# Halved column tiles in the front stages, seven-slot weight units and smaller loads near the end of a streamed encoder step

## The chip, the cores and the metric

The kernel runs on all 8 cores of one Trainium2 chip (two dies of four cores, 0 to 3 and 4 to 7). Each core works by itself on 64 tokens of one sequence and reads the whole set of weights from the chip's memory; no core waits for another inside the kernel. The metric is the device time of the slowest core in microseconds (us), as the median of the runs shown.

## What is computed

One layer of an encoder for 64 tokens a core, in fp32, D = 2048 features:

```
n  = rmsnorm(h);  z = n @ w_in -> q | k, v | u | g_a | g_b     # stages Q, KV, U, GA, GB
A  = windowed attention(q, k, v) with sinks
B  = (trailing means of u, minus u) per group @ pool_group_w   # stage B, four groups of 256 x 256
h += (sigmoid(g_a) * (A @ w_branch_a) + sigmoid(g_b) * (B*scale @ w_branch_b)) @ w_out   # WA, WB, OUT
h += relu(rmsnorm(h) @ w_up)^2 @ w_down                        # UP, DOWN: D_FF = 8192
h += sigmoid(rmsnorm(h) @ w_ple_gate) * rmsnorm(p @ w_ple_proj)  # GATE, P
y  = rmsnorm(h)
```

## The kernel before

The weights lie in the chip's memory as one stream, in the order in which TensorE uses them (`ORDER`): P, Q and KV, GA and U mixed, GB, B, WA and WB in turn, OUT, UP, DOWN, GATE. A panel is 512 output columns of one stage (the last GATE panels are narrower). A block is 128 rows of a panel, and two blocks of 512 columns are one slot of 1024 columns, 128 partitions x 4 KB, 0.524 MB. There are 462 slots. DOWN is slots 302 to 429, GATE the last 32.

SyncE (`load(n)`, L318) issues the loads one after another into a ring of 28 slots in SBUF. Load n may start once TensorE has finished the slots whose place it takes: it waits for the semaphore `used`, which TensorE raises at the end of each slot. The list `LOADS` gives the sizes: loads of 3 and 4 slots in turn up to slot 126, loads of 7 slots up to slot 441, then 4, 3, 3, 2, 2, 2 and five of one slot. A load has one semaphore, and TensorE's first product out of it waits until the whole load has landed. In memory the stream is cut into units of 21 slots (`UNIT`), and a unit is stored as 128 rows, one for each partition, so that the pieces which one load brings to neighbouring partitions lie 84 KB apart.

TensorE (`products`, `side_job`) has 64 tokens only, half of its 128 columns, so in most stages it runs two products side by side: block k with the first half of the array into the upper half of an accumulator (L408), block k+1 into the lower half (L409). ScalarE copies the accumulator to SBUF (`evacuate`, L545, 512 columns). A side job on TensorE then multiplies four chunks by the matrix `pair`, two identities on top of each other, which adds the two halves and turns the result so that features lie on partitions (L488). In the wide GATE panels (`halved`) it is done otherwise: both halves of the array take the same block k, one the first half of its columns, the other the second (L388), the accumulator holds finished sums, ScalarE copies 256 columns, and two transposes by the identity turn them (L484). KV and U use all 128 columns (L393).

Engines other than TensorE and SyncE have little to do: VectorE multiplies, adds residuals and makes the sums of squares of the norms (L704: two equal reductions for each OUT and DOWN panel, next to each other in `sums`), from which the side job `N` (L431, L433) makes the norm factor in the middle of the products, four slots after the last OUT or DOWN panel. The order of products and side jobs on TensorE is fixed by `JOBS_AFTER`.

Of the kernel before, what the change touches and what calls it, by code (L numbers as in the profile page):

```python
# [5 lines left out]
ALU = mybir.AluOpType  # L6
# [26 lines left out]
PER_PAIR = KA // NPAIR  # L33
QUAD = 4 * T
PANEL = 512
UNIT = 21504
SLOT = 1024

GATE_PANELS = ((0, 512), (512, 512), (1024, 512), (1536, 256), (1792, 128), (1920, 128))
# [42 lines left out]


SMALL_FIRST = 126
TAIL = {-21: 4, -17: 3, -14: 3, -11: 2, -9: 2, -7: 2}
LOADS = []
while not LOADS or LOADS[-1][1] < COLUMNS:
    _begin = LOADS[-1][1] if LOADS else 0
    _at = _begin // SLOT
    if _at < SMALL_FIRST:  # L90
        _n = 4 if _at % 7 else 3
    elif _at < SLOTS - 21:
        _n = 7
    else:
        _n = TAIL.get(_at - SLOTS, 1)
    LOADS.append((_begin, _begin + _n * SLOT))
# [6 lines left out]
def load_with(column):  # L103

    return sum(begin <= column for begin, _ in LOADS) - 1
# [19 lines left out]
def columns(panel):  # L125
    return GATE_PANELS[panel[1]][1] if panel[0] == "GATE" else PANEL


def halved(panel):

    return panel[0] == "GATE" and columns(panel) > P


def span(job):
# [70 lines left out]
def encoder_step(nc, x, p_in, gains_in, consts, cache, hist, weights, y, kv_out, pool_out):  # L205
    ctx = ExitStack()
    with ctx:
# [87 lines left out]
        def landing(n):  # L295

            return raw_in[n % LOAD_SEMS], 16 * (n // LOAD_SEMS + 1)
# [34 lines left out]
        def _(pe):  # L332
            seen = {}

            def need(s, v):
                if seen.get(id(s), 0) < v:
                    pe.wait_ge(s, v)
                    seen[id(s)] = v
# [36 lines left out]
            def products(slot):  # L375
                blocks, i, at = BLOCKS[slot], 0, slot * SLOT
                while i < len(blocks):
                    stage, j, k, col, cols = blocks[i]
                    n, depth = ACC[stage, j], DEPTH[stage]
                    if k % depth == 0 and col == 0 and n >= ACCS:  # L380
                        pe.wait_ge(evacuated, n - ACCS + 1)
                    side_by_side = stage not in WIDE and not halved((stage, j))
                    need(*landing(load_with(at + (1 + side_by_side) * cols - 1)))
                    w = raw[:, at % RING:at % RING + cols]
                    if halved((stage, j)):

                        for rows, half in ((slice(0, T), 0), (slice(T, P), cols // 2)):
                            mm = nc.tensor.matmul(acc[n % ACCS][rows, 0:cols // 2], stationary(stage, j, k), w[:, half:half + cols // 2],  # L388
                                                  start=k == 0, stop=k == depth - 1)
                        i, at = i + 1, at + cols  # L390
                        continue
                    if not side_by_side:
                        mm = nc.tensor.matmul(acc[n % ACCS][:, :], stationary(stage, j, k), w, start=k == 0, stop=k == depth - 1)  # L393
                        i, at = i + 1, at + cols
                        continue
                    if (stage, j) == LAST_GATE and k >= KD - TURNED:
                        if k == KD - TURNED:
                            pe.wait_ge(side_taken[JOB[LAST_GATE] % SIDES], JOB[LAST_GATE] // SIDES)
                            pe.wait_ge(turned, 1)
                        mm = nc.tensor.matmul(bank(LAST_GATE)[:, 0:T], w, st_a[:, k * T:(k + 1) * T], start=k == KD - TURNED,  # L400
                                              stop=False)
                        i, at = i + 1, at + cols
                        continue

                    tiled = depth - TURNED if (stage, j) == LAST_GATE else depth
                    first, last = k % depth == 0, k % depth == tiled - 2
                    w2 = raw[:, at % RING + cols:at % RING + 2 * cols]
                    nc.tensor.matmul(acc[n % ACCS][0:T, col:col + cols], stationary(stage, j, k), w, start=first, stop=last)  # L408
                    mm = nc.tensor.matmul(acc[n % ACCS][T:P, col:col + cols], stationary(stage, j, k + 1), w2,  # L409
                                          start=first, stop=last)  # L410
                    if (stage, j) == LAST_GATE and last:
                        mm.then_inc(tiled_done, 1)
                    i, at = i + 2, at + 2 * cols
                mm.then_inc(used, 1)

            def side_job(job):
# [9 lines left out]
                    pe.wait_ge(e_summed, 1)  # L426
                    mm = nc.tensor.matmul(out[:, 0:T], ones[:, :], e_sum[:, :], start=True, stop=True)
                elif name == "N":
                    pe.wait_ge(h_summed, 4 * job[1] + 4)
                    for j in range(4):  # L430
                        mm = nc.tensor.matmul(out[:, 0:1], sums[:, j * P:(j + 1) * P], ones[:, 0:1], start=j == 0, stop=j == 3)  # L431
                    for j in range(4 * job[1]):
                        mm = nc.tensor.matmul(out[:, 1:1 + T], ones[:, :], sums[:, j * P:j * P + T], start=j == 0, stop=j == 3)  # L433
                elif name == "NF":
                    pe.wait_ge(h_summed, 8 + 2 * GATES - 3)
                    nc.tensor.matmul(out[:, 0:T], ones[:, :], sums[:, 0:T], start=True, stop=False)
                    pe.wait_ge(gate_sq, GATES)
                    for c in range(span(LAST_GATE)[0], KD):
# [35 lines left out]
                else:  # L474
# [4 lines left out]
                    if halved(job):  # L479

                        half = span(job)[1] // 2
                        for c in range(half):
                            two = out[:, 0:2 * half * T].rearrange("p (r c t) -> p r c t", r=2, t=T)[:, :, c, :]
                            mm = nc.tensor.transpose(two, z_of(n)[:, c * P:(c + 1) * P], const(C_IDENT, P))  # L484
                        mm.then_inc(side_ready, 1)
                        return
# [132 lines left out]
        def _(dve):  # L619
# [13 lines left out]
            def consume(job):  # L633
# [62 lines left out]
                elif name in ("OUT", "DOWN"):  # L696
# [3 lines left out]
                    dve.wait_ge(*taken(job))  # L700
                    nc.vector.tensor_tensor(quad3(to, j), quad3(h, j), gains(c0, 4 * j, 4), ALU.mult).then_inc(h_gain, 1)
                    dve.wait_ge(h_sq, n + 1)
                    for i in range(2):
                        ins = nc.vector.tensor_reduce(sums[:, j * P + i * T:j * P + (i + 1) * T],  # L704
                                                      chunks(sq, 4 * j, 4).rearrange("p c t -> p t c"), AX.X, ALU.add)
                    ins.then_inc(h_summed, 1)
                elif name == "UP":
                    if j == 0:
                        dve.wait_ge(out_small, 32)
# [3 lines left out]
                elif name == "GATE":  # L713
# [11 lines left out]
                    if j < GATES - 1:  # L725
                        dve.wait_ge(gate_sq, j + 1)
                        nc.vector.tensor_reduce(sums[:, j * T:(j + 1) * T], chunks(sq, first, n).rearrange("p c t -> p t c"),
                                                AX.X, ALU.add).then_inc(h_summed, 1)
                        if j:
                            dve.wait_ge(h_summed, 8 + 2 * j)  # L730
                            nc.vector.tensor_tensor(sums[:, 0:T], sums[:, 0:T], sums[:, j * T:(j + 1) * T],
                                                    ALU.add).then_inc(h_summed, 1)

# [139 lines left out]
```

## Time and profile before

| | |
|---|---|
| Median of 3 runs | 735.67 us (732.62 to 739.2) |
| Profiled execution | 739.1 us, span of its slowest core (core 4) 737.3 us |
| Spans of the cores | 728.5 to 730.7 us on cores 0 to 3, 734.6 to 737.3 us on cores 4 to 7 |
| Granted clock of TensorE, median of a die | 0.870 and 0.860 |
| Busy, core 4 | TensorE 602.2 us (82%), VectorE 67.5 us, ScalarE 70.3 us, GpSimd 9.4 us |
| Moved | 245.07 MB at a mean of 332 GB/s |

Shares are of the span of core 4. The profiled execution took 1.8 us more than the span of its slowest core, which is what lies around the program's instructions. Stretches are given in us from the start of a core's span.

### The profile page before, as it was taken

The page shows a single profiled execution, that of the slowest core. Times are in us where ns is not written, and L with a number is a line of the kernel's source. Part 1 is how long each engine was busy: PE and PEld are TensorE (multiplying, and loading weights), DVE is VectorE, ACT ScalarE, POOL GpSimd, SP SyncE. Part 2 cuts the span into 40 slices and gives each one's busy share as a digit, 9 for nine tenths or more (in the row PEclk, how much of TensorE's full clock was granted, in tenths as well). Part 3 has the DMA queues.
Part 4 walks back from the last instruction along what each step waited for, and adds up shares of the span by engine and source line. Part 5 has one row for each costly group of instructions (what it writes and reads, how often), then busy time and mean ns, then how long its engine had stood idle before and what let it go on. Part 6 is the DMA issues. An engine that isn't in the chain of part 4 may idle for free.

```text
span 737.3 us, 5726 instructions; the slowest of 8 cores (728.5 to 737.3 us)
## 1 busy us (share of the span) xinstructions
PE 602.2 (82%) x2543; PEld 236.6 (32%) x2543; DVE 67.5 (9%) x156; ACT 70.3 (10%) x136; POOL 9.4 (1%) x14
## 2 busy tenths in 40 slices
PE   1399999998978878786977889798778768778996
PEld 0244444444423323322322323232122222222565
DVE  0420300000001111100000000000010010100224
ACT  1121221011100001100100001000000000000012
POOL 0010000000000000000000000000000000000001
PEclk9579999998979998889878877767797897877687
DMA  8999999999999999999999999999999999999991
GB/s 252 342 334 342 335 336 345 335 338 340 340 346 342 346 341 334 344 346 338 338 348 342 348 337 344 345 340 344 338 346 338 350 334 352 341 349 342 334 335 74
DMA packets 14569, 245.07 MB, mean 332 GB/s; under 512 B 1776, under 2 KB 1904, under 8 KB 3408
## 3 DMA queue, kind: packets, MB, share of 16 engines
q1 hardware_dynamic: 13680, 242.82, 96.5%
q10 hardware_dynamic: 864, 1.89, 0.9%
q8 instruction: 20, 0.33, 0.2%
q14 instruction: 5, 0.04, 0.0%
HBM read 243.85 MB, written 0.85 MB: 332 GB/s over the span
## 4 chain that ended last, share of the span: by engine, by line
DMA 61%; PE 37%; DVE 1%; issue 0%; ACT 0%; ACTq 0%; DVEq 0%; POOL 0%
DMA raw<-in_weights 57%; PE acc L408 21%; PE acc L393 6%; PE acc L388 4%; DMA con<-in_consts 4%; PE side L488 3%; PE side L458 1%; PE acc L409 0%; PE side L431 0%; PE side L449 0%; PE side L484 0%; ACT att L580 0%; PE side L433 0%; PE side L464 0%; PE side L473 0%
## 5 line engine op out<-in xcount | busy, mean ns | idle before, releaser
L408 PE MATMUL acc<-raw,hid 128*64 128x512 f32 x256 | 147.4, 737 | 43.4 <-DMA raw<-in_weights 43.4
L408 PE MATMUL acc<-raw,st_a 128*64 128x512 f32 x256 | 145.1, 720 | 34.6 <-DMA raw<-in_weights 34.4
L409 PE MATMUL acc<-raw,hid 128*64 128x512 f32 x256 | 147.4, 738 | 0.0
L409 PE MATMUL acc<-raw,st_a 128*64 128x512 f32 x256 | 145.3, 720 | 0.0
L408 PEld LDWEIGHTS acc<-raw,hid 128*64 128x64 f32 x256 | 40.4, 165 | 144.9 <-issue 84.5
L408 PE MATMUL acc<-raw,x_st 128*64 128x512 f32 x160 | 80.5, 646 | 0.7 <-DMA raw<-in_weights 0.7
L409 PE MATMUL acc<-raw,x_st 128*64 128x512 f32 x160 | 80.5, 646 | 0.0
L408 PEld LDWEIGHTS acc<-raw,st_a 128*64 128x64 f32 x256 | 38.2, 160 | 124.0 <-issue 86.8
L488 PEld LDWEIGHTS side<-pair,z 128*128 128x128 f32 x388 | 56.8, 224 | 60.5 <-issue 60.5
L488 PE MATMUL side<-pair,z 128*128 128x64 f32 x388 | 63.2, 314 | 14.3 <-POOL pair L502 12.4
L408 PE MATMUL acc<-raw,st_b 128*64 128x512 f32 (+1 forms) x94 | 39.0, 565 | 10.5 <-DMA raw<-in_weights 10.5
L393 PE MATMUL acc<-raw,x_st 128*128 128x512 f32 x96 | 43.1, 598 | 0.0
L545 ACT ACTIVATE z<-acc,fac 128x512 f32<-128x512 f32 (+2 forms) x32 | 20.4, 637 | 220.5 <-PE acc L409 198.4
L409 PEld LDWEIGHTS acc<-raw,hid 128*64 128x64 f32 x256 | 40.4, 165 | 0.0
L545 ACT ACTIVATE z<-acc 128x512 f32<-128x512 f32 x22 | 13.1, 597 | 284.8 <-PE acc L409 284.8
L409 PE MATMUL acc<-raw,st_b 128*64 128x512 f32 (+1 forms) x94 | 39.0, 565 | 0.0
L409 PEld LDWEIGHTS acc<-raw,st_a 128*64 128x64 f32 x256 | 38.2, 160 | 0.0
L408 PEld LDWEIGHTS acc<-raw,x_st 128*64 128x64 f32 x160 | 21.3, 146 | 41.7 <-issue 39.0
L388 PE MATMUL acc<-raw,st_b 128*64 128x256 f32 (+1 forms) x256 | 32.1, 418 | 0.0
L408 PE MATMUL acc<-raw,b_st 128*64 128x512 f32 x32 | 19.7, 737 | 7.9 <-DMA raw<-in_weights 7.9
L393 PEld LDWEIGHTS acc<-raw,x_st 128*128 128x128 f32 x96 | 17.6, 190 | 21.9 <-issue 21.9
L712 DVE TENSOR_TENSOR hid<-act_of 128x256 f32<-128x256 f32 x16 | 6.8, 425 | 189.5 <-ACT act_of L589 189.5
(117 smaller groups left out, 299.9 us busy)
## 6 DMA issues: line engine op xcount, KB each, us to landing
raw<-in_weights SPq DMA_DIRECT2D x45, 3584.0 KB, 34.5
raw<-in_weights SPq DMA_DIRECT2D x19, 2048.0 KB, 24.1
raw<-in_weights SPq DMA_DIRECT2D x20, 1536.0 KB, 24.1
raw<-in_weights SPq DMA_DIRECT2D x3, 1024.0 KB, 32.7
raw<-in_weights SPq DMA_DIRECT2D x5, 512.0 KB, 30.9
xt<-in_x ACTq DMA_DIRECT2D x2, 512.0 KB, 17.0
out_y<-sig SPq DMA_DIRECT2D x2, 256.0 KB, 2.4
con<-in_consts ACTq DMA_DIRECT2D x1, 256.0 KB, 26.8
```

The lines of the kernel that those rows point to most:

```text
L388: mm = nc.tensor.matmul(acc[n % ACCS][rows, 0:cols // 2], stationary(stage, j, k), w[:, half:half + cols // 2], start=k == 0, stop=k == de ...
L393: mm = nc.tensor.matmul(acc[n % ACCS][:, :], stationary(stage, j, k), w, start=k == 0, stop=k == depth - 1)
L408: nc.tensor.matmul(acc[n % ACCS][0:T, col:col + cols], stationary(stage, j, k), w, start=first, stop=last)
L409: mm = nc.tensor.matmul(acc[n % ACCS][T:P, col:col + cols], stationary(stage, j, k + 1), w2, start=first, stop=last)
L458: mm = nc.tensor.matmul(out[rows, i * KEYS:(i + 1) * KEYS], q[rows, c * T:(c + 1) * T], kt[rows, p * KEYS:(p + 1) * KEYS], start=True, sto ...
L488: mm = nc.tensor.matmul(out[:, c * T:(c + 1) * T], z_of(n)[:, c * P:(c + 1) * P], pair[:, :], start=job != LAST_GATE, stop=True)
L545: nc.scalar.activation(z_of(n)[:, 0:cols], acc[n % ACCS][:, 0:cols], ACT.Copy, scale=scale).then_inc(evacuated, 1)
L712: nc.vector.tensor_tensor(quad(hid, j), of, of, ALU.mult).then_inc(hid_ready, 1)
```

## The change

Four things change.

- `halved` now also holds for the P, Q, GA, GB and B panels: their products take halves of columns in the way of the wide GATE panels, ScalarE copies 256 columns, and two transposes take the place of four products with `pair`. B gets a branch of its own, since its four blocks of 256 columns belong to two groups.
- `UNIT` is 7 slots in place of 21: a load of seven slots is now one whole unit, and the pieces that a load brings to neighbouring partitions lie 28 KB apart.
- In slots 406 to 440 the five loads of 7 slots become ten of 3 and 4, and the next two change places (3, 4 for 4, 3). There are 97 loads in place of 92.
- The sums of squares for the norm after OUT and DOWN are reduced once a panel and added up on VectorE. The side job N then multiplies once (and, after DOWN, twice) in place of four (and eight) times.

```diff
-UNIT = 21504
+UNIT = 7 * 1024
...
-TAIL = {-21: 4, -17: 3, -14: 3, -11: 2, -9: 2, -7: 2}
+TAIL = {-14: 3, -11: 2, -9: 2, -7: 2}
...
-    if _at < SMALL_FIRST:
+    if _at < SMALL_FIRST or SLOTS - 56 <= _at < SLOTS - 14:
         _n = 4 if _at % 7 else 3
-    elif _at < SLOTS - 21:
+    elif _at < SLOTS - 56:
         _n = 7
...
-    return panel[0] == "GATE" and columns(panel) > P
+    return panel[0] in ("P", "Q", "GA", "GB", "B", "GATE") and columns(panel) > P
...
-                    if k % depth == 0 and col == 0 and n >= ACCS:
+                    if (k == 0 or stage == "B") and n >= ACCS:
                         pe.wait_ge(evacuated, n - ACCS + 1)
-                    side_by_side = stage not in WIDE and not halved((stage, j))
-                    need(*landing(load_with(at + (1 + side_by_side) * cols - 1)))
+                    taken_at_once = 4 if stage == "B" else 1 if stage in WIDE or halved((stage, j)) else 2
+                    need(*landing(load_with(at + taken_at_once * cols - 1)))
                     w = raw[:, at % RING:at % RING + cols]
+                    if stage == "B":
+
+                        for c in range(2):
+                            for rows, g in ((slice(0, T), 0), (slice(T, P), 1)):
+                                from_ = at % RING + (2 * g + c) * cols
+                                mm = nc.tensor.matmul(acc[n % ACCS][rows, 0:cols], stationary(stage, j, k + 2 * g + c),
+                                                      raw[:, from_:from_ + cols], start=c == 0, stop=c == 1)
+                        i, at = i + 4, at + 4 * cols
+                        continue
...
-                    pe.wait_ge(h_summed, 4 * job[1] + 4)
-                    for j in range(4):
-                        mm = nc.tensor.matmul(out[:, 0:1], sums[:, j * P:(j + 1) * P], ones[:, 0:1], start=j == 0, stop=j == 3)
-                    for j in range(4 * job[1]):
-                        mm = nc.tensor.matmul(out[:, 1:1 + T], ones[:, :], sums[:, j * P:j * P + T], start=j == 0, stop=j == 3)
+                    pe.wait_ge(h_summed, 7 * job[1] + 7)
+                    for rows in (slice(0, T), slice(T, P)):
+                        mm = nc.tensor.matmul(out[rows, 0:1], sums[:, 0:T], ones[:, 0:1], start=True, stop=True)
+                    if job[1]:
+                        mm = nc.tensor.matmul(out[:, 1:1 + T], ones[:, :], sums[:, 0:T], start=True, stop=True)
...
                     if halved(job):
 
                         half = span(job)[1] // 2
+                        need(con_in, 16)
...
-                    for i in range(2):
-                        ins = nc.vector.tensor_reduce(sums[:, j * P + i * T:j * P + (i + 1) * T],
-                                                      chunks(sq, 4 * j, 4).rearrange("p c t -> p t c"), AX.X, ALU.add)
-                    ins.then_inc(h_summed, 1)
+                    nc.vector.tensor_reduce(sums[:, j * T:(j + 1) * T], chunks(sq, 4 * j, 4).rearrange("p c t -> p t c"), AX.X,
+                                            ALU.add).then_inc(h_summed, 1)
+                    if j:
+                        dve.wait_ge(h_summed, (0 if name == "OUT" else 7) + 2 * j)
+                        nc.vector.tensor_tensor(sums[:, 0:T], sums[:, 0:T], sums[:, j * T:(j + 1) * T], ALU.add).then_inc(h_summed, 1)
```

SyncE's queue from the last load of four slots in the front on, before (3072, 4096 and 7168 columns are 3, 4 and 7 slots; `used` is TensorE's count of finished slots):

```order
37 L318 DMA raw<-in_weights 128x4096 [waits used]
38 L318 DMA raw<-in_weights 128x7168 [waits used] x45
39 L318 DMA raw<-in_weights 128x4096 [waits used]
40 L318 DMA raw<-in_weights 128x3072 [waits used] x2
41 L318 DMA raw<-in_weights 128x2048 [waits used] x3
42 L318 DMA raw<-in_weights 128x1024 [waits used] x5
```

The same place of the changed kernel:

```order
37 L318 DMA raw<-in_weights 128x4096 [waits used]
38 L318 DMA raw<-in_weights 128x7168 [waits used] x40
39 L318 DMA raw<-in_weights 128x3072 [waits used]
40 L318 DMA raw<-in_weights 128x4096 [waits used]
41 L318 DMA raw<-in_weights 128x3072 [waits used]
42 L318 DMA raw<-in_weights 128x4096 [waits used]
```

Loads of 3 and 4 slots go on in turn from row 39 to row 50; then come one of 3, three of 2 and five of 1, as before. So 35 slots that came in five loads come in ten.

TensorE at the start of GATE, before: the first gate products (L388), the last DOWN panel's side job (L488), and the norm's side job (L431, L433; `sums` holds the sums of squares, `ones` is all ones; `raw_in16` and the like are the semaphores of the loads):

```order
960 L388 MATMUL acc<-raw,st_b 64x256 [waits h_gain,evacuated]
961 L388 MATMUL acc<-raw,st_b 64x256 x3
962 L488 MATMUL side<-pair,z 128x64 [waits evacuated,side_taken0]
963 L488 MATMUL side<-pair,z 128x64 x3
964 L388 MATMUL acc<-raw,st_b 64x256 x4
965 L388 MATMUL acc<-raw,st_b 64x256 [waits h_gain]
966 L388 MATMUL acc<-raw,st_b 64x256 x7
967 L431 MATMUL side<-ones,sums 128x1 [waits h_summed,side_taken1]
968 L431 MATMUL side<-ones,sums 128x1 x3
969 L433 MATMUL side<-sums,ones 128x64 x4
970 L388 MATMUL acc<-raw,st_b 64x256 [waits h_gain,raw_in16]
971 L388 MATMUL acc<-raw,st_b 64x256 x7
```

The same place of the changed kernel (the products' line is L397 now, the side job's L498, the norm's L440 and L442):

```order
867 L397 MATMUL acc<-raw,st_b 64x256 [waits h_gain,raw_in19,evacuated]
868 L397 MATMUL acc<-raw,st_b 64x256 x3
869 L498 MATMUL side<-pair,z 128x64 [waits evacuated,side_taken0]
870 L498 MATMUL side<-pair,z 128x64 x3
871 L397 MATMUL acc<-raw,st_b 64x256 x4
872 L397 MATMUL acc<-raw,st_b 64x256 [waits h_gain]
873 L397 MATMUL acc<-raw,st_b 64x256 x7
874 L440 MATMUL side<-ones,sums 64x1 [waits h_summed,side_taken1]
875 L440 MATMUL side<-ones,sums 64x1
876 L442 MATMUL side<-sums,ones 128x64
877 L397 MATMUL acc<-raw,st_b 64x256 [waits h_gain,raw_in20]
878 L397 MATMUL acc<-raw,st_b 64x256 x7
```

A load now begins with the first gate product (`raw_in19`), where before that product lay inside a load of seven, and the norm's side job has three matrix products where it had eight.

TensorE at the very start, P stage, before (`p_raw` is the embedding):

```order
1 L408 MATMUL acc<-raw,p_raw 64x512 [waits p_loaded,raw_in0]
2 L409 MATMUL acc<-raw,p_raw 64x512
3 L408 MATMUL acc<-raw,p_raw 64x512
4 L409 MATMUL acc<-raw,p_raw 64x512
5 L488 MATMUL side<-pair,z 128x64 [waits paired,evacuated]
6 L488 MATMUL side<-pair,z 128x64 x3
```

The changed kernel there:

```order
1 L397 MATMUL acc<-raw,p_raw 64x256 [waits p_loaded,raw_in0]
2 L397 MATMUL acc<-raw,p_raw 64x256 x7
3 L494 MATMUL side<-con,z 128x2x64 [waits con_in,paired,evacuated]
4 L494 MATMUL side<-con,z 128x2x64
```

Two products of 512 columns become four of 256, four products with `pair` become two transposes, and the first of these waits for the constants (`con_in`) itself as well as for `pair`, which GpSimd makes from them.

## Rows read from the trace of the kernel before

**Rows 1.** Page: GB/s in 40 slices of the span; the weights' queue (packets, MB, share).

```profile
GB/s 252 342 334 342 335 336 345 335 338 340 340 346 342 346 341 334 344 346 338 338 348 342 348 337 344 345 340 344 338 346 338 350 334 352 341 349 342 334 335 74
...
q1 hardware_dynamic: 13680, 242.82, 96.5%
```

**Rows 2.** Page: DMA issues, KB each, median us from issue to landing.

```profile
raw<-in_weights SPq DMA_DIRECT2D x45, 3584.0 KB, 34.5
raw<-in_weights SPq DMA_DIRECT2D x19, 2048.0 KB, 24.1
```

**Rows 3.** Waits of SyncE, core 4: line, waited for, us, times, longest.

```profile
SPq L318 <- PE acc L409: 618.8, 74, 26.9
```

**Rows 4.** Core 4 by stretches: start:end, length, busy (x instructions), clock, DMA, GB/s.

```profile
56.00:110.00 54.00, 52.31 (x205) 23.27 (x205) 9.07 (x20) 11.13 (x29) 0.75 (x1) 0.97 1.00 337
110.00:170.00 60.00, 59.92 (x266) 24.42 (x260) 1.53 (x3) 6.04 (x11) 0.00 (x0) 1.00 1.00 339
...
195.00:400.00 205.00, 164.44 (x696) 61.34 (x694) 17.11 (x41) 18.89 (x34) 0.00 (x0) 0.87 1.00 343
400.00:640.00 240.00, 191.95 (x712) 62.70 (x710) 9.23 (x20) 11.62 (x22) 0.00 (x0) 0.79 1.00 342
```

**Rows 5.** Groups by shape, core 4: engine, tiles, shape, count, busy, mean ns.

```profile
L408 PE MATMUL acc<-raw,hid 128*64 128x512 f32 x256 | 147.4, 737 | 43.4 <-DMA raw<-in_weights 43.4
...
L388 PE MATMUL acc<-raw,st_b 128*64 128x256 f32 x192 | 27.6, 455 | 0.0
```

**Rows 6.** Chain that ended last, core 4: start, us, what.

```profile
59.57 0.84 PE side L488 x8
...
682.84 1.11 PE acc L408
...
692.88 1.16 PE side L431 x8
694.04 1.13 PE side L433 x8
...
702.31 8.56 PE acc L388 x64
710.87 0.42 PE side L484 x2
```

**Rows 7.** Core 0: DMA in 40 slices of 710:730, then its last weight products.

```profile
core 0 of [0, 1, 2, 3, 4, 5, 6, 7], span 730.1 us
DMA  9898999998988885432200000000000000039940
...
721.58 0.66 PE L400 MATMUL side<-st_a,raw 128*128 128x64 f32 x4
```

**Rows 8.** Core 4: the same.

```profile
core 4 of [0, 1, 2, 3, 4, 5, 6, 7], span 737.3 us
DMA  8898999999989898987666531100100000000000
...
728.47 0.76 PE L400 MATMUL side<-st_a,raw 128*128 128x64 f32 x4
```

**Rows 9.** Core 5: the same.

```profile
core 5 of [0, 1, 2, 3, 4, 5, 6, 7], span 737.2 us
DMA  9998999988899999798653322221000000000000
...
728.22 0.76 PE L400 MATMUL side<-st_a,raw 128*128 128x64 f32 x4
```

**Rows 10.** Cores 4 and 0 by stretches, columns as in rows 4.

```profile
682.80:692.90 10.10, 10.06 (x53) 0.72 0.96 343
...
700.00:710.00 10.00, 8.72 (x74) 4.82 (x70) 2.11 (x5) 0.86 (x2) 0.85 (x1) 1.00 0.99 341
```

**Rows 11.** Waits in 686:730 of core 0.

```profile
PE acc L388 <- DMA raw<-in_weights: 3.7, 4, 1.2
```

More of the change, by code:

```diff
@@ L391, in products @@
                         continue
-                    if not side_by_side:
+                    if stage in WIDE:
                         mm = nc.tensor.matmul(acc[n % ACCS][:, :], stationary(stage, j, k), w, start=k == 0, stop=k == depth - 1)
@@ L428, in side_job @@
                 elif name == "N":
-                    pe.wait_ge(h_summed, 4 * job[1] + 4)
-                    for j in range(4):
-                        mm = nc.tensor.matmul(out[:, 0:1], sums[:, j * P:(j + 1) * P], ones[:, 0:1], start=j == 0, stop=j == 3)
-                    for j in range(4 * job[1]):
-                        mm = nc.tensor.matmul(out[:, 1:1 + T], ones[:, :], sums[:, j * P:j * P + T], start=j == 0, stop=j == 3)
+                    pe.wait_ge(h_summed, 7 * job[1] + 7)
[3 more added lines that the diff above has]
+                        mm = nc.tensor.matmul(out[:, 1:1 + T], ones[:, :], sums[:, 0:T], start=True, stop=True)
                 elif name == "NF":
-                    pe.wait_ge(h_summed, 8 + 2 * GATES - 3)
+                    pe.wait_ge(h_summed, 14 + 2 * GATES - 3)
                     nc.tensor.matmul(out[:, 0:T], ones[:, :], sums[:, 0:T], start=True, stop=False)
@@ L729, in consume @@
                         if j:
-                            dve.wait_ge(h_summed, 8 + 2 * j)
+                            dve.wait_ge(h_summed, 14 + 2 * j)
                             nc.vector.tensor_tensor(sums[:, 0:T], sums[:, 0:T], sums[:, j * T:(j + 1) * T],
```

## The prediction, made before the changed kernel ran

> **What bounds the kernel now.** I read the page's slices first, then the waits of the loads, then the stretches, and last the end of each core.
>
> The stream of weights runs from the first slice to the last but one at 334 to 352 GB/s [rows 1]; 242.82 MB of the 245.07 MB moved are its queue's. At the 342 GB/s of the long middle [rows 4] these bytes take 710 us of the 737.3 us span. In every stretch of rows 4 the DMA share is 1.00: the DMA engines never stand still. SyncE does wait for TensorE, 618.8 us in 74 waits [rows 3], but that only says that the ring is full: the loads that it issues afterwards wait behind others in the queue. A load of 4 slots takes 24.1 us from issue to landing and one of 7 slots 34.5 us [rows 2], while by the rate above they need 2.10 MB / 342 = 6.1 us and 10.7 us for themselves. So 18 to 24 us of other loads stand ahead of each: TensorE could be that much later, in the median, before the stream has a gap.
>
> TensorE is nearly always busy in the front: 52.31 of 54 us and 59.92 of 60 us [rows 4]. It looks like the bound there and isn't, as the DMA share beside it says. After 195 us it is busy 80% of the time and waits for loads.
>
> What is left is the end. Its cost is how long a core needs once the stream is through. On core 0 the DMA slices fall to zero at slice 21 of 40, 0.5 us each, so at 720.0 us, its last weight products (L400) start at 721.58, and the span ends at 730.1 [rows 7]. On core 4 the zeros begin at 724.5 us, L400 starts at 728.47 and the span ends at 737.3 [rows 8]; on core 5 it is 725.0, 728.22 and 737.2 [rows 9]. From the stream's end to L400 these are 1.6, 4.0 and 3.2 us. Core 0 comes to its end waiting for loads (3.7 us in 4 waits between 686 and 730 us [rows 11]); core 4's chain of waits shows its last load-bound step at 682.84 us and TensorE alone from there on [rows 6]. The slow cores are late by two things: 4.5 to 5 us of a slower stream, and 1.6 to 2.4 us of a TensorE that trails it.
>
> **Why TensorE trails.** The load whose landing stands at 682.8 us on core 4 holds slots 427 to 433. TensorE was idle until then, starts at the lower level of its clock, 1.2 GHz (the first matmul takes 1.11 us; the mean granted clock of 682.8 to 692.9 is 0.72 of 2.4 GHz [rows 10]), and does 3 DOWN slots, 4 gate slots, the side job and the norm, the last ending at 694.04 + 1.13 = 695.2 us [rows 6]. That is 12.3 us for a load that takes 10.7 us of stream. So the next load has landed for a while when TensorE comes to it, and TensorE makes up only 1.53 - 1.07 = 0.46 us a slot (8.56 us for 64 products is 8 slots [rows 6]; a slot of stream is 0.524 MB / 342 = 1.53 us), side jobs not counted. The 21 slots with finer loads are then too few.
>
> **The change, part by part.**
>
> *Smaller loads in slots 406 to 440.* With loads of 3 and 4, slots 427 to 429 land 4 x 1.53 = 6.1 us earlier, at about 676.7 us. TensorE does the DOWN slots before 682.8 us and then needs for the four gate slots 4 x 1.07, the side job about 1.2 and the norm: it is through at about 689 us instead of 695.2. From there it is ahead of the loads and waits for each, as core 0 does (busy 8.72 of 10 us [rows 10]). Its delay at the end falls to core 0's 1.6 us: minus 2.4 us on core 4, minus 1.6 us on core 5. Of core 4 with 737.3 - 2.4 = 734.9 us and core 5 with 737.2 - 1.6 = 735.6 us, the slower counts: the largest span falls by **1.7 us**. Bounds: nothing (a core like core 0 has nothing to give) to 2.4 us.
> The price is 5 more loads and shorter pieces. The front has loads of this size and runs at 337 to 339 GB/s beside 342 to 343 with loads of 7 [rows 4]. 35 slots are 18.35 MB: 54.1 us at 339, 53.7 at 342. That is **plus 0.5 us**, with bounds of 0 (the front also carries other transfers) and 0.8 us (337).
>
> *Halved columns in the front.* The products cost the same: 147.4 us for 128 slots is 1.15 us a slot (DOWN, blocks side by side), 27.6 us for 24 slots is 1.15 us too (gate, halved) [rows 5]. The side job falls from 0.84 us to 0.42 us (both [rows 6]) for 16 panels (4 P, 2 Q, 4 GA, 4 GB, 2 B): 6.7 us less on TensorE, and ScalarE copies half the columns. All of this lies beside the stream, in stretches where the DMA share is 1.00, so it is worth **0**. Were the cover gone, it would be 6.7 us of gain; and if halving cost more than it saves, the 18 us of queue ahead of each load would hide it. The new wait for the constants stands where TensorE already waited for `pair`, which is made from them; the products of P and Q queue behind it as before. 0.
>
> *One reduction, fewer norm products.* N after DOWN falls from 1.16 + 1.13 us for 16 instructions [rows 6] to 6 instructions, about 0.7 us: 1.6 us less on core 4, where TensorE is the bound; but the smaller loads already make it wait there, so this is not added (without them it would give up to 1.6 us). VectorE adds three short sums after each stage in place of the second reductions; N waits for the last of them, some 0.3 us, and stands four slots, over 4 us, behind the panel. 0.
>
> *Units of seven slots.* The trace shows no other layout. By the mechanism, the same bytes in pieces of the same size come from addresses 28 KB apart instead of 84 KB. The bounds are the slowest and the fastest slice among those with loads of 7, 334 and 352 GB/s [rows 1]: 242.82 MB take 727 and 690 us beside 710, so plus 17 to minus 20 us. I take **0**: the loads of 3 and 4 slots leave holes between their pieces, those of 7 leave others, and the rates differ by 1% only, most of which the size explains.
> The Trainium skill, page "DMA: Bandwidth & Descriptors", section "Latency and other measured facts", says that copies slow down when the rows lie a large power of two apart, and that laying tiles out contiguously helps. 84 KB is no such distance; that the stream runs at 342 GB/s from it [rows 4] agrees with that, and by this rule the sum stays as it is. The same page (section on the iDMA fabric) has about 702 GB/s for two cores that stream at once, 351 each, by which an ideal layout would give an estimated 18 us; that is the second rival.
>
> **Sum.** 0.5 - 1.7 = -1.2 us against the profiled 739.1 us, so 737.9 us for an execution like it. It is one of the slowest of the runs shown; the fastest, 732.62 us, is nearly the 730.7 us of the better die's slowest core plus 1.8 us, and such an execution has little lag to lose. Against the median I take 1 us: 735.67 - 1.0, about **734.7 us**. A measurement of this kernel can tell about 1%, 7 us, from no change.
>
> **The rivals.**
> 1. *The forecast*: the stream keeps its rate within 0.3%, the end loses its lag. 732.5 to 737 us. Chance 0.60.
> 2. *The layout speeds the stream up.* A load of seven slots becomes one whole block of 3.67 MB, and the reads of 16 engines lie closer. For: the slices scatter between 334 and 352, so the memory and not the engine may set the rate. Against: the rates of both load sizes are near each other. From 0.3% to the 352 of the best slice: minus 3 to minus 21 us. At 1%: 735.67 - 1.2 - 7.1, 727.4 us. Chance 0.22, of which 0.13 below 728.3.
> 3. *The layout slows it down*, the case on the other side. The pieces that engines read at once come from a third of the address range, and so may meet in the same parts of the memory. Place: the whole stream. Each 0.1% is 0.7 us; it decides from a loss of 0.2%, where it eats the gain of the end, and at 1% gives 735.67 - 1.2 + 7.1 = 741.6 us. For: the loads whose pieces are shorter than their distance, 3 and 4 slots, are the slower ones now. Against: the same as above. Chance 0.13, of which 0.04 above 743.
> 4. *The end doesn't shorten*: TensorE, at the low clock after every wait, trails even with small loads, and the extra loads cost their 0.5 us: 736.2 us. For: the granted clock of 0.72. Against: core 0 with the same work waits for its loads. Chance 0.05.
>
> **How the numbers follow.** The likeliest case gives 734.7. Leaving out about 1 in 10 on either side, the range goes from 728 (most of the second case's lower part out) to 739 (half of the third). Faster by over 1%: 0.13; slower by over 1%: 0.04; within 1%: 0.83.
>
> **What would show it.** In the new trace: GB/s in 200:400 at 342 to 344 (the layout does nothing; 346 or more is rival 2, under 341 rival 3). TensorE's waits for loads between 686 and 730 us on cores 4 and 5, where there were none on core 4. From the stream's end to L400's counterpart some 1.6 to 2 us on every core. The front side jobs at about 0.42 us, DMA share still 1.00 there, and the stream's end unmoved by them. The largest error would be in the layout's zero, for which no row speaks directly.

## The result and the profile after

The changed kernel takes **732.39 us** (median of 22 runs, 730.81 to 735.36) beside 735.9 us (22 runs, 732.08 to 740.07) of the kernel before: ratio 0.9949, 95% interval 0.9935 to 0.9963, 3.5 us less. The forecast was 734.7 us, 1.0 us less than the median then known. The spread is narrower too: before went up to 740 us, the changed kernel stays under 735.4.

The page of the profiled execution (731.83 us, slowest core 7), the same lines as [rows 1] and [rows 2]:

```profile
span 730.0 us, 6181 instructions; the slowest of 8 cores (726.8 to 730.0 us)
...
GB/s 235 347 340 341 334 341 345 342 341 345 345 346 347 347 339 346 334 347 347 341 348 339 347 347 340 352 339 353 340 341 346 342 341 347 341 348 347 344 342 138
...
q1 hardware_dynamic: 14400, 242.82, 96.9%
...
raw<-in_weights SPq DMA_DIRECT2D x40, 3584.0 KB, 34.6
raw<-in_weights SPq DMA_DIRECT2D x24, 2048.0 KB, 34.6
```

The bytes are the same. A load of 4 slots now lands 34.6 us after its issue (median), not 24.1. Five of the 24 are new ones near the end, but the run below that has the halved columns and the old loads says the same of the old 19: 34.4 us. TensorE frees the ring earlier, and over 10 us more of other loads stand ahead of each.

Core 4 by stretches, as in [rows 4]:

```profile
56.00:110.00 54.00, 51.92 (x348) 29.28 (x348) 9.05 (x20) 11.56 (x31) 0.00 (x0) 1.00 1.00 338
110.00:170.00 60.00, 49.42 (x310) 26.79 (x312) 1.10 (x2) 4.12 (x9) 0.00 (x0) 0.94 1.00 344
...
195.00:400.00 205.00, 173.02 (x677) 63.39 (x677) 15.76 (x40) 18.29 (x33) 0.00 (x0) 0.79 1.00 346
400.00:640.00 240.00, 194.72 (x728) 63.30 (x726) 8.18 (x19) 11.61 (x22) 0.00 (x0) 0.80 1.00 344
```

Two things are to be seen. In 110:170 TensorE is busy 49.42 us of 60 where it was 59.92, with the DMA share at 1.00 both times. And from 195 us on the stream of this core runs at 346 and 344 GB/s where it was 343 and 342. In the mean of the eight cores the rate of 200:400 goes from 343.9 to 345.3 GB/s.

The groups that answer to [rows 5], here of core 7; the third is the front's halved products, the fourth the transposes, the last the six short sums:

```profile
L417 PE MATMUL acc<-raw,hid 128*64 128x512 f32 x256 | 138.2, 697 | 44.7 <-DMA raw<-in_weights 44.7
...
L397 PE MATMUL acc<-raw,st_b 128*64 128x256 f32 x192 | 25.7, 421 | 8.2 <-DMA raw<-in_weights 4.8 <-issue 3.5
L397 PE MATMUL acc<-raw,x_st 128*64 128x256 f32 x640 | 79.3, 398 | 12.5 <-DMA raw<-in_weights 12.5
L494 PE MATMUL side<-con,z 128*128 128x128 f32 x39 | 9.2, 320 | 14.9 <-POOL pair L512 13.5 <-ACT z L555 1.5
L717 DVE TENSOR_TENSOR sums<-sums 128x64 f32<-128x64 f32 x6 | 1.4, 225 | 0.2
```

79.3 us for 80 slots, against 80.5 us of the page before (core 4): halving leaves the products as they were. The side jobs shrink more than was forecast. On core 4, in 20:195, their products keep TensorE busy for 19.0 us where it was 33.3 us, and TensorE as a whole for 147.8 us where it was 161.2. The forecast had 6.7 us less.

The end, core 4: its DMA in slices of 0.5 us from 705 us (compare [rows 8]) with the GB/s moved and the queues of these 20 us, its waits for loads in 686:730, where it had none, and its last weight products; then the waits and the products of core 5 [rows 9]:

```profile
DMA  9999999998798897877643211000001000000000
GB/s 320 369 303 352 352 360 295 287 279 295 279 352 328 320 336 295 287 303 287 254 188 164 107 66 41 25 33 25 25 0 33 0 0 0 0 0 0 0 0 0
...
q1 hardware_dynamic: 823, 3.45, 48.3%
q8 instruction: 2, 0.03, 0.6%
...
PE acc L397 <- DMA raw<-in_weights: 4.4, 5, 1.7
...
720.97 0.66 PE L409 MATMUL side<-st_a,raw 128*128 128x64 f32 x4
```

```profile
PE acc L397 <- DMA raw<-in_weights: 7.8, 5, 3.5
...
718.89 0.66 PE L409 MATMUL side<-st_a,raw 128*128 128x64 f32 x4
```

The slice that stands alone at 720.0 us is no part of the stream: it is a packet of the queue q8, which brings instructions. Weights (q1) come until 719.6 us. In 717.5:719.5 they are 14 packets and 0.05 MB in all, one packet at a time, about 27 GB/s, which a slice of the share shows as 0. The products start 1.4 us after the last of them. Read by q1 alone, core 4 of the kernel before has its last weights at 723.9 us and a distance of 4.6 us (its slice at 724.0 is such a packet too), and core 5 has 725.0 us and 3.2 us, now 717.5 and 1.4. Over all eight cores the distance is 1.4 to 2.0 us, where it was 1.4 to 4.6.

So the lag is gone. But the stream itself ends earlier too: by 4.3 us on core 4, and by 3.1 us in the mean of the eight cores of these two executions (718.7 for 721.8 us). That the forecast didn't have.

### The profile page after: what moved, and what is told of

It is laid out like the page before. It is cut to its first block, busy times and chain, and to the rows that moved or that the text cites. A ratio compares the mean times of both kernels' runs of the same rounds, so it can differ in the third digit from the quotient of the medians.

```text
span 730.0 us, 6181 instructions; the slowest of 8 cores (726.8 to 730.0 us)
## 1 busy us (share of the span) xinstructions
PE 566.0 (78%) x2769; PEld 236.6 (32%) x2769; DVE 64.8 (9%) x154; ACT 66.9 (9%) x136; POOL 9.4 (1%) x14
## 3 DMA queue, kind: packets, MB, share of 16 engines
q1 hardware_dynamic: 14400, 242.82, 96.9%
## 4 chain that ended last, share of the span: by engine, by line
DMA 71%; PE 26%; issue 1%; DVE 1%; ACT 0%; ACTq 0%; DVEq 0%; SPq 0%; POOL 0%
DMA raw<-in_weights 67%; PE acc L417 11%; PE acc L397 7%; PE acc L402 6%; DMA con<-in_consts 4%; PE side L498 1%; PE side L467 1%; PE side L494 0%; PE acc L418 0%; ACT att L590 0%; PE side L458 0%; PE side L473 0%; PE side L482 0%; ACT z L555 0%; ACTq L612 0%
## 5 line engine op out<-in xcount | busy, mean ns | idle before, releaser
L417 PE MATMUL acc<-raw,hid 128*64 128x512 f32 x256 | 138.2, 697 | 44.7 <-DMA raw<-in_weights 44.7
L417 PE MATMUL acc<-raw,st_a 128*64 128x512 f32 x256 | 142.9, 711 | 37.3 <-DMA raw<-in_weights 37.3
L418 PE MATMUL acc<-raw,st_a 128*64 128x512 f32 x256 | 143.0, 711 | 0.0
L418 PE MATMUL acc<-raw,hid 128*64 128x512 f32 x256 | 138.2, 697 | 0.0
L397 PE MATMUL acc<-raw,x_st 128*64 128x256 f32 x640 | 79.3, 398 | 12.5 <-DMA raw<-in_weights 12.5
L397 PEld LDWEIGHTS acc<-raw,x_st 128*64 128x64 f32 x640 | 45.4, 142 | 41.5 <-DMA raw<-in_weights 14.0
L498 PEld LDWEIGHTS side<-pair,z 128*128 128x128 f32 x260 | 36.4, 216 | 29.9 <-issue 29.9
L417 PE MATMUL acc<-raw,st_b 128*64 128x512 f32 (+1 forms) x94 | 36.1, 528 | 11.1 <-DMA raw<-in_weights 11.1
L498 PE MATMUL side<-pair,z 128*128 128x64 f32 x260 | 41.3, 308 | 0.1
L555 ACT ACTIVATE z<-acc 128x512 f32<-128x512 f32 (+1 forms) x22 | 11.9, 539 | 278.9 <-PE acc L418 261.3
L397 PE MATMUL acc<-raw,st_b 128*64 128x256 f32 (+1 forms) x256 | 29.4, 384 | 8.9 <-DMA raw<-in_weights 5.5
L418 PE MATMUL acc<-raw,st_b 128*64 128x512 f32 (+1 forms) x94 | 36.2, 528 | 0.0
L397 PEld LDWEIGHTS acc<-raw,st_b 128*64 128x64 f32 x256 | 17.9, 147 | 19.4 <-DMA raw<-in_weights 7.5
L417 PE MATMUL acc<-raw,a_st 128*64 128x512 f32 x32 | 18.7, 709 | 6.6 <-DMA raw<-in_weights 6.4
## 6 DMA issues: line engine op xcount, KB each, us to landing
raw<-in_weights SPq DMA_DIRECT2D x40, 3584.0 KB, 34.6
raw<-in_weights SPq DMA_DIRECT2D x24, 2048.0 KB, 34.6
raw<-in_weights SPq DMA_DIRECT2D x5, 512.0 KB, 34.6
```

Of the source, the lines that this page charges most:

```text
L498: mm = nc.tensor.matmul(out[:, c * T:(c + 1) * T], z_of(n)[:, c * P:(c + 1) * P], pair[:, :], start=job != LAST_GATE, stop=True)
L555: nc.scalar.activation(z_of(n)[:, 0:cols], acc[n % ACCS][:, 0:cols], ACT.Copy, scale=scale).then_inc(evacuated, 1)
```

## The experiments

The experiments were measured in three jobs, each on another chip, and each ratio is to the kernel before in its own job, with its 95% interval; a version has 5 to 12 runs. Small differences between ratios of different jobs are less certain than those within one. "The weights' end" is the last packet of the queue q1 on a core. Rates named for a kernel as a whole are the mean of its eight cores' GB/s in 200:640 of its one profiled execution; it was 343.6 before and is 344.8 after.

### The parts, one at a time

**Units of seven slots alone.**

```diff
-UNIT = 21504
+UNIT = 7 * 1024
```

> The kernel before with one edit: the weights lie in units of 7 slots in place of 21 (pieces of neighbouring partitions 28 KB apart, not 84). Theory L (the layout carries the part of the 3.5 us that the shorter end doesn't explain): 0.2 to 0.35% faster, 1.5 to 2.5 us, GB/s in 200:400 and 400:640 up by 1 to 2 on the cores of both dies, and TensorE's trail at the end as before. Rival, the forecast's own zero (the layout does nothing, and all of the gain comes from the end and the other edits): ratio 1.000 within the interval, GB/s 342 to 344 as before.

Measured: **0.9954**, interval 0.9939 to 0.9969, 732.95 beside 735.55 us; rate 345.5. The layout carries most of the change, more than theory L gave it. The profiled execution was the longest of this kernel's (737.81 us), and shows something else. All of die 0 was at a granted clock of 0.81 in 56:195. Core 3 of it, by stretches, and core 6 of the other die:

```profile
110.00:170.00 60.00, 60.00 (x205) 23.80 (x205) 2.21 (x4) 5.19 (x9) 0.00 (x0) 0.81 0.92 307
...
400.00:640.00 240.00, 199.00 (x726) 64.78 (x724) 7.81 (x18) 11.30 (x22) 0.00 (x0) 0.77 1.00 345
```

```profile
110.00:170.00 60.00, 59.27 (x258) 23.65 (x258) 1.46 (x3) 6.04 (x11) 0.00 (x0) 1.00 1.00 345
...
400.00:640.00 240.00, 187.99 (x724) 62.05 (x722) 9.23 (x20) 11.60 (x22) 0.00 (x0) 0.83 1.00 346
```

At a clock of 0.81 TensorE is busy 60.00 of 60 us, frees the ring too late, and the stream gets gaps: DMA share 0.92 and 307 GB/s. 60 x (345 - 307) / 345 is 6.6 us in this stretch, and the spans are 736.0 us on core 3 and 727.8 us on core 6. The cover that the forecast put over the front's TensorE work is there at full clock, and gone at this one. The products still trail in this run, as theory L expected: they start 1.4 to 3.5 us after the weights' end.

**Small loads alone.**

```diff
-TAIL = {-21: 4, -17: 3, -14: 3, -11: 2, -9: 2, -7: 2}
+TAIL = {-14: 3, -11: 2, -9: 2, -7: 2}
...
-    if _at < SMALL_FIRST:
+    if _at < SMALL_FIRST or SLOTS - 56 <= _at < SLOTS - 14:
...
-    elif _at < SLOTS - 21:
+    elif _at < SLOTS - 56:
```

> The kernel before with one edit: slots 406 to 447 come in loads of 3 and 4. The forecast's term: 1 to 1.7 us faster in the median (0.15 to 0.25%), the cores' time from the stream's end to L400 down to 1.6 to 2 us on every core, the stream's rate unchanged. Rival (TensorE trails all the same, or the end was no cost in the median run): ratio 1.000, L400 still 3 to 4 us after the stream's end on some cores. Theory M (small loads carry the whole gain): 3 us or more faster.

Measured: **1.0016**, interval 0.9995 to 1.0038; rate 343.1. The lag did shrink at the end of each core, and that gave nothing in the time. Core 5's waits for loads in 686:730 and its last weight products, in a profiled execution of 735.71 us:

```profile
PE acc L388 <- DMA raw<-in_weights: 4.9, 4, 3.1
...
725.30 0.66 PE L400 MATMUL side<-st_a,raw 128*128 128x64 f32 x4
```

TensorE waits for its loads there, as it does on all eight cores (3.9 to 5.2 us each), and on all eight the distance from the weights' end to the products is 1.3 to 1.4 us. But core 5's weights end only at 723.9 us, and the mean end of the eight cores is 721.8 us, as before: TensorE no longer trails a stream that is no earlier.

**Halved columns and short norm alone**: the changed kernel with the old constants.

```diff
-UNIT = 7 * 1024
+UNIT = 21504
...
-TAIL = {-14: 3, -11: 2, -9: 2, -7: 2}
+TAIL = {-21: 4, -17: 3, -14: 3, -11: 2, -9: 2, -7: 2}
...
-    if _at < SMALL_FIRST or SLOTS - 56 <= _at < SLOTS - 14:
+    if _at < SMALL_FIRST:
...
-    elif _at < SLOTS - 56:
+    elif _at < SLOTS - 21:
```

> The changed kernel with the old layout (units of 21 slots) and the old loads (7 slots up to 441): only the halved columns in the front stages and the single sums for the norm are left of the change. The forecast: the front's TensorE work is hidden, 0; the shorter norm job gives up to 1.6 us on cores where TensorE trails at the end, so 0 to 1 us faster in the median. TensorE gets to waiting for loads some 30 us earlier in the front, DMA share there still 1.00. Rival (a TensorE that is earlier in the front lets loads be issued earlier and the stream gains from a deeper queue): 1.5 us or more faster, and GB/s up by 1 or more in 56:170.

Measured: **0.9989**, interval 0.9971 to 1.0007, 734.68 us; rate 343.8. Within what was forecast, and no sign of a gain by a deeper queue. In its profile all eight cores wait 3.3 to 6.9 us for loads in 686:730, with loads of seven up to slot 441, and start their last products 1.4 to 1.7 us after the weights' end: the shorter work on TensorE removes the trail without the small loads.

**The whole change again.**

> The changed kernel once more, as the sum to which the three parts are to be held: 3.5 us faster (ratio 0.995). If the parts simply add, the three ratios of this job multiply to this one within their intervals; if they fall short of it by more than 0.2%, two of them need each other.

Measured: **0.9942**, interval 0.993 to 0.9954; rate 345.1. The product of the three parts is 0.9954 x 1.0016 x 0.9989 = 0.9959, 0.17% short, within the intervals. The mean span of a run's eight cores, less exposed to the one slowest core, says where the gain lies: its median is 727.7 us for the whole change beside 730.9 us, so all cores gain, not the slowest alone. The units of seven have 729.0, the small loads 731.5, the halves and the norm 730.6: -1.9, +0.6 and -0.3 us, half of the -3.2 us of all together. Whether the parts need each other these runs do not settle.

### What it is about the layout

Each of the next starts from the kernel before, except the two with blocks, which start from the changed one.

**Units of 7 slots with holes**: rows of a unit 36 KB apart.

```diff
-UNIT = 21504
+UNIT = 7 * 1024
+PITCH = 9 * 1024
...
-    weights = stream.reshape(P, UNITS, UNIT).transpose(1, 0, 2).reshape(UNITS * P, UNIT)
+    weights = np.zeros((UNITS * P, PITCH), np.float32)
+    weights[:, 0:UNIT] = stream.reshape(P, UNITS, UNIT).transpose(1, 0, 2).reshape(UNITS * P, UNIT)
```

> The kernel before with units of 7 slots whose rows are stored 36 KB apart in place of 28 (8 KB of unused memory behind each row), so that a load of 7 is no longer one block without holes. Theory D (the distance between the pieces counts: the nearer the better): like the units of 7 without holes, ratio 0.995 to 0.997. Theory H (what counts is that a load is one block without holes): back to 1.000.

Measured: **1.0016**, interval 0.9998 to 1.0034; rate 342.9. Nearer pieces with holes give nothing.

**Units of 77 and of 462 slots** (`UNIT = 77 * 1024`, `UNIT = 462 * 1024`).

> The kernel before with units of 77 slots: pieces of neighbouring partitions lie 308 KB apart, not 84. Theory D (distance): slower than before, ratio 1.003 to 1.01, with GB/s in 200:400 below 342. Theory H (holes): as before, 1.000, since a load has holes in both.

> The kernel before with one unit for the whole stream: pieces of neighbouring partitions lie 1848 KB apart. Theory D: slower again than units of 77, ratio above 1.005. Theory H: 1.000. If units of 77 and of 462 are equal and both slower than before, the distance has saturated.

Measured: **0.9989** (0.997 to 1.0008), rate 343.9, and **0.9984** (0.9968 to 1.0001), rate 343.5. Theory D, that nearer is better, falls: 36, 84, 308 and 1848 KB are alike within some 0.3%, and the farthest is if anything the best.

**Units of 14 slots** (`UNIT = 14 * 1024`), rows 56 KB apart.

> The kernel before with units of 14 slots: rows of neighbouring partitions 56 KB apart, every load of 7 takes half of each row and so has holes. Theory H' (only a load without holes gains): 0.999 to 1.001, and 200:400 at 343 GB/s. Theory D (distance, with 84 KB and more already saturated, which would fit the equal times of 84, 308 and 1848 KB but not 36 KB): 0.996 to 0.998.

Measured: **1.0089**, interval 1.0069 to 1.0108, 742.05 us; rate 342.6. Neither theory has this. A layout can slow the kernel down too, as the forecast's third rival had it. Core 4 (110:170) and core 2 (110:170, 200:400) of the profiled execution, then core 4's DMA in slices of 0.625 us from 710 us:

```profile
110.00:170.00 60.00, 60.00 (x199) 24.04 (x199) 2.21 (x4) 5.18 (x9) 0.00 (x0) 0.81 0.94 314
```

```profile
110.00:170.00 60.00, 58.31 (x252) 23.27 (x252) 1.53 (x3) 6.04 (x11) 0.00 (x0) 1.00 0.99 344
...
200.00:400.00 200.00, 150.69 (x651) 56.63 (x648) 16.21 (x39) 17.90 (x32) 0.00 (x0) 0.89 1.00 340
```

```profile
DMA  7998989999898999999877764333321100000000
GB/s 301 393 393 301 347 328 380 360 341 334 275 367 321 354 295 301 308 354 354 315 315 328 302 275 203 157 138 131 125 98 79 66 0 0 0 0 0 0 0 0
```

Three things are seen in this execution: a middle at 340 GB/s on core 2, the gaps at a clock of 0.81 again on core 4, and an end at which the 16 DMA engines finish far apart: from slice 20 (counted from 0) to slice 32, 7.5 us, the share falls from 0.7 to 0. In the mean of the eight cores 7.7 us pass from the last slice of 0.5 us with a share of 0.7 or more (718.7 us) to the weights' end (726.4 us); before it was 4.0 us (717.8 to 721.8). Which of the three costs how much was not isolated. The gaps alone are not it: cores 4 and 5 have them, but the shortest span of the eight is 733.7 us, longer than the 731.4 us that a core of the kernel before takes in the mean of this job.

**Each load a block of its own**, on the changed kernel; then the same with 20 KB instead of 16 KB between the pieces of the loads of 4 slots.

```diff
-                nc.sync.dma_start(raw[:, begin % RING:begin % RING + end - begin],
-                                  weights[u * P:(u + 1) * P, at:at + end - begin]).then_inc(raw_in[n % LOAD_SEMS], 16)
+                nc.sync.dma_start(raw[:, begin % RING:begin % RING + end - begin],
+                                  weights[begin * P:end * P].rearrange("(p c) -> p c", p=P)).then_inc(raw_in[n % LOAD_SEMS], 16)
...
-    weights = stream.reshape(P, UNITS, UNIT).transpose(1, 0, 2).reshape(UNITS * P, UNIT)
+    weights = np.concatenate([stream[:, begin:end].reshape(-1) for begin, end in LOADS])
```

> The changed kernel with each load stored as one block of its own, also those of 3, 4, 2 and 1 slots (their pieces 12 to 16 KB apart, no holes). Theories D and H both say: the front's GB/s (56:195, loads of 3 and 4) rises from 338 to 341 towards the 344 to 346 of the middle, and the time falls by 0.5 to 1 us more than the changed kernel's, ratio 0.993 to 0.994. Rival (short pieces cost by themselves): front rate and time as in the changed kernel, ratio 0.994 to 0.995.

> The changed kernel with each load as a block of its own, but the pieces of the loads of 4 slots 20 KB apart in place of 16. Theory P (what cost the kernel with blocks its gain was the distance of 16 KB, a power of two, in the front's loads): 126 slots come 1 to 1.6 us earlier than there, ratio 0.994 to 0.996. Rival (short blocks are slow at any distance, as neighbouring engines read from one small stretch of the memory): 1.000 as with blocks.

Measured: **1.0002** (0.9982 to 1.0022), rate 344.0, and **0.9999** (0.9983 to 1.0015), rate 344.4. The loads of seven lie where they lie in the changed kernel in the first of the two, and yet its whole gain is gone. Theory P falls as well: without the 16 KB the time is the same. The ends have the long tails again, core 3 of the second, slices of 0.625 us from 710 us:

```profile
DMA  9998976443232220000000000000000000991000
GB/s 334 334 328 308 321 275 236 190 164 125 111 131 118 111 85 26 26 26 26 26 26 26 0 26 0 0 0 0 0 0 0 13 0 16 377 383 62 0 0 0
```

From slice 7 at 236 GB/s to slice 23, 10 us, fewer and fewer engines work; the last slices at 26 GB/s are about one engine's share of 340. In the mean of its eight cores the last slice of 0.5 us with a share of 0.7 or more ends at 715.1 us, 2.7 us earlier than in the kernel before, but the weights' end is 720.9 us, only 0.9 us earlier; in the first of the two it is 716.3 and 722.8 us. In these single executions, then, the bulk of the stream is earlier and the tail is longer.

### How the parts go together

**The changed kernel without the small loads.**

> The changed kernel with the old loads (7 slots up to 441). The small loads alone were worth nothing or less (1.0016 by themselves), and the halved columns with the shorter norm job ended every core 1.8 us behind its stream without them. So: equal to the changed kernel, 0.9942, or up to 0.15% better. Rival, the forecast's mechanism in another place (with a faster stream TensorE trails again unless the loads are small): 1 us or more slower than the changed kernel, L400 3 us or more after the stream's end.

Measured: **0.9973**, interval 0.9962 to 0.9985; rate 344.3. Not equal: 0.24% to 0.31% short of the whole change. Nor by the rival's mechanism: six of its cores wait 2.1 to 5.4 us for loads in 686:730, cores 0 and 1 0.2 and 0.9 us, and the products start 1.4 to 2.0 us after the weights' end. It also gains less than the units of seven alone, 0.9954, which it contains; the product with the halves and the norm would be 0.9943. Those are ratios of another job, and the intervals of 0.9954 and 0.9973 overlap, but it says that the worth of the layout isn't known better than 0.3% to 0.5%.

**The changed kernel with loads of seven from slot 28 on** (`SMALL_FIRST = 28`).

> The changed kernel with loads of 7 from slot 28 on (small loads in the first 28 slots only). Theory H' (a load of seven slots that is a whole unit without holes streams about 0.5% faster, 1.5 us over 280 slots): another 98 slots come so, up to 0.8 us less, ratio 0.993 to 0.994. Rival (in the front TensorE frees the ring so late that a load of 7 has to wait and the stream gets gaps): DMA share under 1.00 in 56:170 and 1 us or more slower than the changed kernel.

Measured: **0.996**, interval 0.9943 to 0.9977; rate 344.0. No gain over the changed kernel, and no gaps either, with a DMA share of 1.00 on all cores in 56:195; core 4 in the front:

```profile
56.00:110.00 54.00, 51.39 (x327) 28.37 (x325) 9.06 (x20) 11.55 (x31) 0.00 (x0) 1.00 1.00 337
110.00:170.00 60.00, 48.04 (x288) 25.90 (x290) 1.10 (x2) 4.11 (x9) 0.00 (x0) 0.91 1.00 343
```

No version measured faster than the changed kernel.

## Where the prediction held and where it failed

- **What bounds the kernel**: held. In all fourteen profiled executions the time is 9.9 to 10.6 us more than the start of the last weight products on the core that starts them last, and with the changed kernel those wait for the stream. What the forecast took for the stream's speed, the rate in the middle, is not enough: 344.4 GB/s in 200:640 went with a ratio of 0.9999 (blocks with 20 KB), 344.0 with 0.996 (loads of seven from slot 28). Gaps in the front and the tail at the end count as well.
- **Why the end was late, and what would mend it**: the mechanism held; on cores 4 and 5 the trail is gone, and with the small loads alone the distance is 1.3 to 1.4 us on every core. One reading was off: the forecast took a packet of instructions at 724.0 us on core 4 for the end of the weights, so its 4.0 us were 4.6, and core 0's 1.6 were 1.4. Core 5's 725.0 stands, though the row shown has zeros from 724.0 on: a single engine was still at work. With that the term would have been -1.9 instead of -1.7 us. The price was wrong. The forecast gave the small loads -1.7 + 0.5 = -1.2 us; by themselves they measured 1.0016, so +1.2 us with bounds of -0.4 and +2.8. The 1.7 us was read from one execution of 739.1 us, near the top of the runs, in which two cores of one die trailed. In the median it gave nothing that could be measured, since the weights' end did not move.
- **Halved columns worth 0**: right in the median, 0.9989 with 1 inside, together with the norm. The work that they take off TensorE was put at 6.7 us and is 14.3 us of side jobs, with the same DMA share of 1.00. The reason, "18 us of queue ahead of each load would hide it", was a median over the kernel at the clock of one profile. On dies at a clock of 0.81 in the front the queue ran dry twice (core 3 of the units of seven alone, 307 GB/s; core 4 of the units of 14, 314 GB/s), each time with the old front. Whether the halved front holds at 0.81 no profile here shows. An estimate from its 49.42 us at a clock of 0.94 gives 49.42 x 0.94 / 0.81 = 57 us of work in 60, and in 56:110 it is busy 51.92 of 54 us at a clock of 1.00 already, so there is little room or none. None of the changed kernel's 22 runs had a die whose mean clock over the run was below 0.83, so their narrower spread doesn't show it either. Two versions with the halved front had one run each with a die at 0.82, and both stayed near their medians (732.4 us for 733.23, 733.31 us for 733.52); a third, with blocks, took 737.64 us for 735.78.
- **The short norm, not added**: held in kind, it is a second remedy for the trail; it was not tried apart from the halved columns.
- **Units of seven slots worth 0**: this is the step that failed, and by the medians it is most of the result. The term was 0 and measured 0.9954, 735.9 x 0.0046 = 3.4 us (2.3 to 4.5 by the interval). The second rival (layout speeds the stream up) is what happened, in its lower part, at a chance of 0.22; of its two reasons, "closer reads" falls with the 36 KB, and "one whole block of 3.67 MB" holds for all the versions that gained over 0.2% but not for the two with blocks, which have such loads and gain nothing. The sign that it had named, 346 GB/s or more in 200:400, was not clearly reached: the cores have 344 to 346. The bounds of 334 and 352 GB/s were far too wide to help: the scatter of slices is not the range of layouts.
- The Trainium skill's rule, page "DMA: Bandwidth & Descriptors", section "Latency and other measured facts" (rows a large power of two apart are slow, 512 KiB and more in its measurement; pad them or lay tiles out contiguously), was held to leave the sum alone. None of the layouts here has such a distance, so the runs don't test it. They show effects beside it: 56 KB is no power of two and cost 0.9%, and blocks without any holes for every load gave nothing.
- **The sum**: -1.0 us forecast, -3.5 us measured, inside the range of 728 to 739. That the time fell as forecast is in part luck: the term that carried the forecast, the small loads, gave nothing by itself, and the one put at 0 carried most.

**What is open.** Why the units of seven gain is not settled. One regularity is seen: the seven profiled executions in which a load of seven is one block without holes run at 344.0 to 345.5 GB/s in 200:640, mean 344.6, the seven with holes at 342.6 to 343.9, mean 343.3. The means are 1.2 GB/s apart, 0.36%, of 710 us 2.5 us; the two groups all but touch, at 344.0 and 343.9. It doesn't say why the kernels with blocks for the small loads lose it again; their ends suggest that the engines drift apart, but this was not isolated. Which property of the layout counts (distance, holes, or which addresses are read at the same time) was not separated. Nor is it clear why the small loads are worth some 0.25% on units of seven and halved columns and nothing alone; the two were compared over different jobs and chips.

## What to carry to other kernels

When one transfer stream is busy all the time, a change of where its bytes lie is the first term to price, not the last; a row of the old layout can't price it, so give it a range of its own and run it alone. Cover depends on the clock: ask how deep the queue is in the stretch where the engine is busiest and at the lowest clock that any core shows, not in the median. A lag read on the slowest core of one long execution is worth less in the median than it looks. And read the end of a stream by its own queue: a share of 0 can hide one engine that still works, and a share of 1 tenth can be a packet of another queue.

## What the runs showed of the hardware

- The same 242.82 MB in the same pieces, against rows 84 KB apart: 0.9954 at 28 KB and no holes, 1.0016 at 36 KB, 1.0089 at 56 KB, 0.9989 at 308 KB, 0.9984 at 1848 KB. The order isn't one of distance.
- The DMA share of all six is 1.00 in 200:640, at rates from 342.6 to 345.5 GB/s: the share did not tell them apart.
- The engines of a core finish apart, seen here at the end as a tail of slices with falling share: 7.5 and 10 us in the two tails shown. The products out of the last loads wait for the last engine: on core 4 of the changed kernel single packets of weights came until 719.6 us at about 27 GB/s, and the products started at 720.97.
- At a granted clock of 0.81 in 56:195, TensorE was busy 60.00 of 60 us in 110:170 and the stream fell to 307 GB/s on core 3, while core 6 of the other die, at 1.00 there, kept 345 GB/s in the same execution.
